# A hybrid decoder layer on eight cores: prefix tiles loaded from ScalarE's queue into buffers of an earlier stage

## The edit

The buffers `hpl`, `kpp` and `vpp` are allocated right behind `Cb`, so that they lie where `cqT` (queries of the attention) and the ring `KV` (cached keys and values of the attention) were; the tensors `C0f`, `C0b`, `qs` and `kj` move behind them. The prefix tiles are loaded from ScalarE's queue and no longer from SyncE's: the first four after the exponentials of the eighth prompt tile in the mix stage, which follow the last read of `cqT`, each later one behind ScalarE's copy of the v product (`fv`) of the tile whose buffer it fills. The waits for the last `yfc` stores, and VectorE's clearing of `qs`, move from ahead of the heads to the first `acc`.

```diff
         Cb = [alloc(hds, "Cb%d" % i, [128, 4, 512], BF16) for i in range(2)]
+        hpl = [alloc(hds, "hpl%d" % i, [128, D], BF16) for i in range(4)]
+        kpp = alloc(hds, "kpp", [128, 8, 512], BF16); vpp = alloc(hds, "vpp", [128, 8, 512], BF16)
         C0f = [alloc(hds, "C0f%d" % i, [128, 2048], F32) for i in range(2)]
         C0b = alloc(hds, "C0b", [128, 2048], BF16)
         qs = alloc(hds, "qs", [128, 4, 16, 32], BF16)
         kj = [alloc(hds, "kj%d" % i, [128, 512], BF16) for i in range(2)]
-        hpl = [alloc(hds, "hpl%d" % i, [128, D], BF16) for i in range(4)]
-        kpp = alloc(hds, "kpp", [128, 8, 512], BF16); vpp = alloc(hds, "vpp", [128, 8, 512], BF16)
...
             # ScalarE
+                def h_load(u):
+                    act.dma_start(out=hpl[u % 4][:], in_=hps[u % 8]).then_inc(s_hl[u % 4], 16)
...
                     if step[0] == "exp":
                         weights(i, (i + 1) % 9)
+                        if i == 7:
+                            for u in range(4):
+                                h_load(u)
...
                 act.wait_ge(s_g, 27)
-                act.wait_ge(s_yc[0], 16 * 5)
-                act.wait_ge(s_yc[1], 16 * 4)
                 for step in head_steps():
                     op, h = step[0], step[1]
                     if op == "fv":
                         evac(step, vpp[:, step[2], :])
+                        if h * 8 + step[2] + 4 < 32:
+                            h_load(h * 8 + step[2] + 4)
                     elif op == "acc":
                         if h:
                             act.wait_ge(s_cpo, 16 * h)
+                        else:
+                            act.wait_ge(s_yc[0], 16 * 5)
+                            act.wait_ge(s_yc[1], 16 * 4)
...
             # VectorE
-                for b in range(2):
-                    dve.wait_ge(s_yc[b], 16 * (5 - b))
...
-                dve.memset(qs[:], 0.0).then_inc(s_qs, 1)
-                dve.wait_ge(s_qs, 1)
                 for step in head_steps():
...
                     elif op == "acc":
                         acc(h)
+                        if h == 0:
+                            for b in range(2):
+                                dve.wait_ge(s_yc[b], 16 * (5 - b))
+                            dve.memset(qs[:], 0.0).then_inc(s_qs, 1)
+                            dve.wait_ge(s_qs, 1)
...
             # SyncE
-                def h_load(u):
-                    if u >= 4:
-                        sp.wait_ge(*full(("fv", (u - 4) // 8, (u - 4) % 8)))
-                    sp.dma_start(out=hpl[u % 4][:], in_=hps[u % 8]).then_inc(s_hl[u % 4], 16)
-
...
-                for u in range(4):
-                    h_load(u)
                 for step in head_steps():
                     op, h = step[0], step[1]
-                    if op == "fv":
-                        u = h * 8 + step[2] + 4
-                        if u < 32:
-                            h_load(u)
-                    elif op == "acc" and h == 0:
+                    if op == "acc" and h == 0:
                         n_load(0)
                         c0_load(0)
```

## The computation

```python
def mlstm_chunk_step(carry, inp):
    C0, n0, m0 = carry
    q, k, v, ig, lf = inp
    ...
    num = jnp.einsum('bhts,bhsd->bhtd', s, v) + inter_w[..., None] * jnp.einsum('bhvk,bhtk->bhtv', C0, q)
    den = jnp.sum(s, axis=-1) + inter_w * jnp.einsum('bhk,bhtk->bht', n0, q)
    h = num / jnp.maximum(jnp.abs(den), jnp.exp(-m))[..., None]
    ...
    C_new = decay[..., None, None] * C0 + jnp.einsum('bhs,bhsv,bhsk->bhvk', w, v, k)
    n_new = decay[..., None] * n0 + jnp.einsum('bhs,bhsk->bhk', w, k)
    return (C_new, n_new, m_new), h
```

## Where the time went without the edit

| | |
|---|---|
| time, median of 3 runs | 2764.8 us (2763.09 to 2766.91) |
| the profiled execution's own time | 2776.27 us |
| its span, slowest core (core 2) | 2774.7 us |
| spans of the eight cores | 2714.3 to 2774.7 us |
| mean granted TensorE clock, core 2 | 0.941 |
| TensorE matmul busy (PE) | 2371.3 us, 85% of the span |
| VectorE (DVE), ScalarE (ACT), GpSimd (POOL) busy | 752.4, 614.5, 53.8 us |
| TensorE's idle time ahead of products with `s_hpl`, released by its load | 85.2 us |

### Profiler output for the unedited kernel

How to read it: one execution, slowest core, us unless ns; L and a number is a source line. 1 busy time by engine, 2 the same in 40 slices (tenths; PEclk the granted TensorE clock), 3 DMA queues, 4 the chain that set the end, 5 groups by cost and what they waited for, 6 DMA issues and landing times.

```text
span 2774.7 us, 36179 instructions; the slowest of 8 cores (2714.3 to 2774.7 us)
## 1 busy us (share of the span) xinstructions
PE 2371.3 (85%) x13106; PEld 1212.3 (44%) x13266; DVE 752.4 (27%) x1452; ACT 614.5 (22%) x896; POOL 53.8 (2%) x104
## 2 busy tenths in 40 slices
PE   0787987847999799988999799795599999999898
PEld 0553544423444344433444344332366566666443
DVE  0421122210124422244222522335122121212133
ACT  0422224410123321332213321233101111110111
POOL 0000010000000000000000000000000000000000
PEclk9998999978999999999999999896799999999987
DMA  9476876451366365664556545654555747555832
GB/s 194 141 180 140 160 136 101 75 106 54 73 169 179 127 188 126 176 180 136 173 141 175 167 145 128 199 213 132 116 126 113 165 92 154 123 118 122 171 129 114
DMA packets 72952, 392.27 MB, mean 141 GB/s; under 512 B 8888, under 2 KB 15160, under 8 KB 43070
## 3 DMA queue, kind: packets, MB, share of 16 engines
q0 software_dynamic: 15296, 136.08, 29.3%
q1 hardware_dynamic: 57486, 253.87, 26.7%
HBM read 428.80 MB, written 97.65 MB: 190 GB/s over the span
## 4 chain that ended last, share of the span: by engine, by line
PE 71%; DMA 14%; DVE 5%; issue 4%; ACT 2%; SPq 2%; another core or an unknown queue 2%; DVEq 0%; ACTq 0%; POOL 0%; POOLq 0%
PE ps L434 65%; DMA s_C0f<-sC 3%; DMA s_hpl<-hps 2%; DVE s_C0f L1373 2%; PE ps L772 2%; DMA s_yt<-yin 2%; DMA Cs<-s_C0f 1%; DMA mv<-s_kvf 1%; PE ps L441 1%; PE ps L778 1%; DVE s_gbc L1358 1%; DMA s_W<-w_out 1%; DMA np_<-s_nst 1%; DMA yin<-s_yfc 1%
## 5 line engine op out<-in xcount | busy, mean ns | idle before, releaser
L434 PE MATMUL ps<-s_W,s_hT 128*128 128x512 bf16 x3076 | 709.8, 385 | 43.9 <-ACT s_ea L939 17.2
L434 PE MATMUL ps<-s_hT,s_W 128*128 128x384 bf16 x3456 | 595.0, 328 | 8.7 <-DVE s_hT L1090 4.3
L434 PEld LDWEIGHTS ps<-s_W,s_hT 128*128 128x128 bf16 x3168 | 307.3, 99 | 413.8 <-issue 75.9
L434 PEld LDWEIGHTS ps<-s_hT,s_W 128*128 128x128 bf16 x3456 | 338.6, 98 | 239.0 <-issue 20.4
L434 PE MATMUL ps<-s_W,s_hpl 128*128 128x512 bf16 x997 | 255.3, 413 | 89.2 <-DMA s_hpl<-hps 85.2
L434 PE MATMUL ps<-s_yt,s_W 128*128 128x384 bf16 x1536 | 274.4, 327 | 31.0 <-DMA s_yt<-yin 31.0
L1373 DVE SCALAR_TENSOR_TENSOR s_C0f<-s_C0f,s_dsall,ps 128x512 f32<-128x512 f32 x256 | 174.2, 743 | 207.3 <-PE ps L778 155.8
L434 PEld LDWEIGHTS ps<-s_yt,s_W 128*128 128x128 bf16 x1536 | 150.4, 98 | 131.7 <-issue 33.1
L434 PEld LDWEIGHTS ps<-s_W,s_hpl 128*128 128x128 bf16 x1024 | 103.9, 104 | 224.1 <-issue 130.6
L1057 ACT ACTIVATE s_bs<-ps 128x384 bf16<-128x384 f32 x144 | 70.7, 491 | 571.8 <-PE ps L434 571.7
L434 PE MATMUL ps<-s_W,s_mT 128*128 128x512 bf16 x564 | 147.4, 430 | 9.0 <-DMA s_W<-w_out 6.1
(11 more groups left out here) (223 smaller groups left out, 1434.5 us busy)
## 6 DMA issues: line engine op xcount, KB each, us to landing
s_W<-w_in POOLq DMA_DIRECT2D x40, 2048.0 KB, 19.1
s_C0f<-sC SPq DMA_DIRECT2D x64, 1024.0 KB, 6.0
Cs<-s_C0f SPq DMA_DIRECT2D x64, 1024.0 KB, 5.3
s_yt<-yin SPq DMA_DIRECT2D x24, 768.0 KB, 6.3
s_yt<-yin SPq DMA_DIRECT2D x12, 1536.0 KB, 11.3
s_hpl<-hps SPq DMA_DIRECT2D x32, 512.0 KB, 3.9
s_xt<-xm SPq DMA_DIRECT2D x9, 1024.0 KB, 5.3
s_yt<-xm SPq DMA_DIRECT2D x9, 1024.0 KB, 4.8
```

Source lines behind the costliest of these rows:

```text
L434: ins = pe.matmul(out, lhsT=lhs[n], rhs=rhs[n], start=(n == 0), stop=(n == len(lhs) - 1))
```

## Forecast, written ahead of the run

The prediction took TensorE to bound the kernel around the change, idle before the first prefix product. Its sum, -20 + 12 = -8 us, gave 2757 us, between 2744 and 2770; faster 0.54, the same 0.28, slower 0.18.

## Measured

Change in run time: -0.68%.

| | before | after |
|---|---|---|
| time, median of three runs | 2764.8 us | 2742.7 us (2739.58 to 2747.33) |
| ratio after to before, 95% interval | | 0.9932 [0.9903, 0.9960] |
| the profiled execution's own time | 2776.27 us | 2742.73 us |
| spans of the eight cores | 2714.3 to 2774.7 us | 2727.9 to 2741.1 us |

Runs in which the cores of one die show a lower clock and a longer time (one of each kernel here, above 3000 us) are left out, here and in the experiments. The kernel is faster: by the ratio 18.8 us of 2764.8, between 11 and 27.

The account below looks back on a forecast made before the run.

Parts of the forecast that it names:

- took the store out of the chain: Before the first prefix product: new buffers lie where nothing is stored from, and four first loads leave before the weights.
- 20 us of gain: First prefix product: with only the weights left to wait for, it moves from about 610 to about 590 us.
- 12 us for late reloads: Prefix tile reloads of all heads: ScalarE issues them behind its own copy, late; 12 us charged in all.
- 19.5 us for all twelve: Heads 1 to 3: TensorE's twelve waits for reloads grow by 19.5 us if ScalarE issues behind its copies.
- a discount: Late reloads: some 8 us go if the issue doesn't wait for the copy's end; another queue may land tiles sooner.
- the slower side that the forecast had named: Late issues paid in full, and issues delaying ScalarE's state copies: -20 + 22.5 + 6 gives 2773 us; slower 0.18.
- head 0 at about 3 us: Prefix of head 0: its four reload waits grow by a bare ScalarE copy and its issue, about 3 us.

## Looking back

### Why the forecast was right in its direction, and where its sum was off

**The main cause.** The kernel became faster, 2742.7 against 2764.8 us (ratio 0.9932, interval 0.9903 to 0.9960), because the first prefix product no longer waits for the last stores of the stage before. Before, the loads of the prefix tiles stood in SyncE's program behind a wait for these stores, and TensorE stood idle until a 24.73 us store and the tile load behind it had landed. Now the loads leave ahead of the stores, the tiles are in SBUF before the mix stage ends, and only the k weights are waited for. The stretch between the last product of the mix stage and the first prefix product fell from 28.2 to 10.8 us, mean of the eight cores. With the new places and the early loads, but all loads issued by SyncE, the kernel had the same ratio, 0.9936, and a stretch of 10.7 us; with the loads on ScalarE's queue, but the old places and the old waits, it had 1.0010 and 28.9 us. So it is the early load and not the queue.

**Not shown: that the new places were needed.** The forecast took the store out of the chain by giving the tiles buffers from which nothing is stored. But the old buffers did not share SBUF with the tile `yfc` whose store was waited for: by the order and sizes of the allocations, `hpl` lay on parts of `KV`, `bufb` and `pT`, `kpp` and `vpp` on parts of `pT`, `yat`, `yfp`, `ea` and `aTt`, while `yfc` lay behind all of these, where the heads have `bz` and `yfm`. In the trace of before (core 2, 540 to 612 us) the last products that read the first of these, `KV`, and the last, `aTt`, start at 567.5 and 573.5 us (by tile):

```profile
L547 PE MATMUL ps<-s_KV,s_gbc x24: 272/272/283, 546.6 to 567.5; 128*32 128x256 bf16 x24
```

```profile
L641 PE MATMUL ps<-s_Vp,s_aTt x16: 272/273/273, 554.1 to 573.5; 128*128 128x256 bf16 x16
```

The last store of `yfp`, issued at 570.7 us, had landed 2.3 us later. So the old places were free some 30 us before the wait for `yfc` ended at 605.7 us: that wait was wider than the places asked for. Issuing the loads ahead of it with the buffers left where they were may have brought the same gain; every run moved places and waits together, so this is open.

**Right: what bounds the kernel there, and what is left.** The forecast followed the chain back from TensorE's wait to the store, and asked what the product would wait for next. The next limit was the landing of the k weights, at 589.7 us in the trace of before, which gave 20 us of gain. Measured, on the core that this was read from, the stretch fell from 31.0 to 11.3 us, 19.7 us; over all cores 17.4 us.

**Wrong: the twelve reloads of heads 1 to 3, charged too high.** The forecast charged 12 us for late reloads in all, most of it there. It took the end of ScalarE's copy in the trace of before as the time at which a reload written behind it would leave: 1.6 and 2.2 us behind SyncE's issue for two tiles of head 1, 19.5 us for all twelve, with a discount. (The 0.32 us that it counted for an issue on ScalarE stood in rows of SyncE's queue; on ScalarE it was 0.33 us.) The waits did not grow at all, 37.1 against 37.4 us. With a wait for the copy's end put ahead of each reload, the twelve waits grew to 60.4 us and the kernel to 2777.9 us, slower than before (ratio 1.0063). That is the slower side that the forecast had named, and the run comes near its 2773 us: it would have been the outcome had the issue stood behind the copies.

**Missed: what the freed queue sends.** The forecast priced head 0 at about 3 us, for a copy and its issue. The prefix of head 0 did take 4.7 us more, near the 3 by luck, as the reason was another. SyncE before sat in the waits for the reloads and sent its first state loads only after them, at about 693 us. Freed, it sends them as soon as the stores have landed, at 610 to 612 us, just ahead of the first reload at 614.89 us, which then takes 8.80 us. With these state loads held until the last v product of head 0, the reload took 3.25 us, the four waits fell from 19.6 to 15.1 us and the prefix to 92.1 us, near the 91.6 us of before. The Trainium skill, page "DMA: Bandwidth & Descriptors", section "Issuing engines are not separate DMA queues", says that transfers of all issuing engines share the same 16 DMA engines; the 8.80 against 3.25 us agree.

**The sum.** By the stages the change is worth 17.4 - 4.7 = 12.7 us. The ratio gives 18.8 us with an interval from 11 to 27 us, so the two agree; the 6 us between them were not traced to anything. The forecast counted 20 us gained and 12 lost: the gain was 2.6 us too large, and the loss too large by the reloads of heads 1 to 3, which cost nothing. Its 2757 us lie above what was measured. By the ratio the changed kernel takes 2746.0 us, at the lower end of the stated range of 2744 to 2770 us; the median of 2742.7 us lies 1.3 us below it.

### What to carry to other kernels

When TensorE waits for a load that stands behind a store, work out from the allocations whether the load's buffer lies where that store reads. Here it did not, and loads issued ahead of the wait took the store out of the chain; the next limit (here the weights' landing) could be read from the trace before. A DMA issue written behind a copy on ScalarE costs nothing here as long as it needs no more than the copy's own wait; a wait for the copy's end turns it into a delay that TensorE pays in full. And ask what a freed queue will send next: a one-line hold on loads that nobody needs yet kept them off the transfer that was waited for (8.80 us without the hold, 3.25 us with it), though the gain in the whole time, 2736.6 against 2742.7 us, is not clear of the noise.

### What the runs showed of the hardware that was not expected

A DMA issue on ScalarE overtook the engine's own copies: it left at 905.40 us, while the copy ahead of it in the program ran from 906.62 us. In the mix stage too the first four issues left between 563.64 and 564.98 us, while the exponentials written ahead of them ran until 565.5 us.

With the reloads held back until the copy had ended, the heads grew by more than the waits: by 32.2 us, of which 23.3 were waits for reloads, and TensorE's matmuls were busy 6.6 us longer at a mean granted clock of 0.934 instead of 0.944 (means of eight cores, one execution each). In head 1 of core 3 the four k products behind the reloads took 22.8 instead of 17.8 us, and the granted clock was 0.85 instead of 0.95; over all heads of that core no loss was left. That the longer waits lowered the clock is a guess; no run shows it.
